# Sums of squares of query and key heads in two F32R parts, and cached keys dealt out anew

**Trace summary.** One profiled execution on the slowest core, in us unless ns is written; L12 is line 12 of the kernel. 1 busy time (PEld: TensorE's weight loads), 2 busy tenths in 40 slices (PEclk: granted clock), 3 DMA queues, 4 the chain that ended last, 5 costly groups with the idle time before them and its releaser, 6 DMA issues.

```text
span 2373.3 us, 47751 instructions
## 1 busy us (share of the span) xinstructions
PE 2347.7 (99%) x19984; PEld 2322.4 (98%) x19984; DVE 1745.9 (74%) x2169; ACT 1135.4 (48%) x1664; POOL 397.4 (17%) x396
## 2 busy tenths in 40 slices
PE   8999999999999989999999999999999999999999
PEld 7999999999999989999999999999999999999999
DVE  6369987784655698887878787888888888876333
ACT  6333434344423555555555555554646464645221
POOL 0011211122102300303030303030303030313000
PEclk9999999999999999999999999999999999999999
DMA  5255867665424533939392939283838384786223
GB/s 216 89 189 194 301 231 270 221 210 174 153 91 127 184 104 103 197 107 197 107 196 101 197 107 195 101 188 107 188 117 179 118 179 125 174 182 238 95 89 108
DMA packets 135735, 382.63 MB, mean 161 GB/s; under 512 B 14042, under 2 KB 58458, under 8 KB 126818
## 3 DMA queue, kind: packets, MB, share of 16 engines
q1 hardware_dynamic: 72594, 285.16, 34.6%
q0 software_dynamic: 62640, 94.28, 20.8%
q10 hardware_dynamic: 288, 0.14, 0.0%
HBM read 309.18 MB, written 73.55 MB: 161 GB/s over the span
## 4 chain that ended last, share of the span: by engine, by line
PE 90%; DVE 7%; ACT 1%; DMA 1%; issue 1%; SPq 0%; DVEq 0%; ACTq 0%
PE out_ps L1995 22%; PE tok_mix L2250 16%; PE pair_ps L2250 13%; PE out_ps L2323 10%; PE out_ps L2234 9%; PE out_ps L2250 8%; PE pair_ps L2323 5%; PE tok_mix L2323 2%; PE pair_ps L2034 1%; DVE dot_s L1445 1%; PE out_ps L2128 1%; DVE k_ring L1444 1%; DVE w_lo L1413 1%; DMA w_raw<-w_units 1%; DVE op_lo L1892 1%
## 5 line engine op out<-in xcount | busy, mean ns | idle before, releaser
L1995 PE MATMUL out_ps<-x_hi,w_hi 128*128 128x260 f32 x1792 | 377.1, 292 | 9.7 <-DVE w_lo L1540 7.8
L1184 ACT ACTIVATE w_hi<-w_sum 128x1024 fp32r<-128x1024 f32 (+1 forms) x252 | 215.4, 855 | 306.2 <-DVE w_sum L1701 211.0
L1995 PE MATMUL out_ps<-x_hi,w_lo 128*128 128x260 f32 x1792 | 361.7, 283 | 0.0
L1995 PE MATMUL out_ps<-x_lo,w_hi 128*128 128x260 f32 x1792 | 361.2, 283 | 0.0
L1184 ACT ACTIVATE w_hi<-w_raw 128x1024 fp32r<-128x1024 f32 (+1 forms) x306 | 261.5, 866 | 136.6 <-PE out_ps L2234 102.4
L1689 DVE TENSOR_TENSOR w_lo<-w_sum,w_hi 128x1024 fp32r<-128x1024 f32 (+1 forms) x252 | 244.4, 970 | 110.3 <-ACT w_hi L1184 109.7
L893 POOL DMA_DIRECT2D h_dram<-staging x110 | 151.8, 1541 | 917.6 <-DVE staging L1850 899.2
L2250 PE MATMUL tok_mix<-op_hi,w_lo 128*128 128x260 f32 x1056 | 298.1, 282 | 0.0
L2250 PE MATMUL tok_mix<-op_lo,w_hi 128*128 128x260 f32 x1056 | 297.5, 282 | 0.0
L2250 PE MATMUL tok_mix<-op_hi,w_hi 128*128 128x260 f32 x1056 | 297.1, 281 | 0.3 <-DVE w_lo L1689 0.3
L1995 PEld LDWEIGHTS out_ps<-x_hi,w_hi 128*128 128x128 f32 x1792 | 279.0, 189 | 18.4 <-issue 14.8
(11 more groups left out here) (329 smaller groups left out, 6015.4 us busy)
## 6 DMA issues: line engine op xcount, KB each, us to landing
w_raw<-w_units SPq DMA_DIRECT2D x239, 512.0 KB, 4.0
w_raw<-w_units SPq DMA_DIRECT2D x57, 1024.0 KB, 4.9
w_fifth<-w_units SPq DMA_DIRECT2D x58, 512.0 KB, 3.7
h_dram<-staging POOLq DMA_DIRECT2D x110, 260.0 KB, 7.0
k_ring<-cache_k SPq DMA_DIRECT2D x50, 512.0 KB, 5.4
v_ring<-cache_v POOLq DMA_DIRECT2D x43, 512.0 KB, 5.2
h_dram<-part POOLq DMA_DIRECT2D x50, 260.0 KB, 6.6
acc<-cache_v POOLq DMA_DIRECT2D x21, 512.0 KB, 5.4
```

The costliest lines, as they stand in the source:

```text
L1184: act.activation(dst, src, ACT.Copy).then_inc(hi_done, 1)
L1995: mm = pe.matmul(out_ps[:, 2 * (t % 2) + a, 0:HALF], w[:, u % 2, cols], x[:, a * HALF:(a + 1) * HALF], start=first and n == 0, stop=last a ...
```

**Starting point.**

- median of 3 runs: 2373.78 us (2373.34 to 2375.7)
- profiled execution, its time / its span: 2374.94 / 2373.3 us
- TensorE busy: 2347.7 us, 99%
- VectorE busy: 1745.9 us, 74%
- ScalarE busy: 1135.4 us, 48%
- chain that ended last: PE 90%, DVE 7%, ACT 1%, DMA 1%, issue 1%
- ACT w_hi 128x1024 (L1184), mean: 855 and 866 ns
- DVE w_lo 128x1024 (L1689), mean: 970 and 1222 ns

**Reference program.**

```python
q = rmsnorm(q.reshape(B, L, SB_HEADS, HEAD_DIM), g_q)
k = rmsnorm(k.reshape(B, L, SB_HEADS, HEAD_DIM), g_k)
...
vc = layernorm(gelu(vc), sgu_ln_g, sgu_ln_b)                  # channel mix
mixed = einsum('hts,bcshd->bcthd', tril(w_s), chunks(vc)) + b
o_cm = gelu(u) * mixed
...
z = einsum('bqhd,bkhd->bhqk', q, k) * SCALE + bias            # stick breaking
log_keep = where(causal, log_sigmoid(-z), 0)
a = where(causal, exp(log_sigmoid(z) + cumsum_after(log_keep)), 0)
o_sb = einsum('bhqk,bkhd->bqhd', a, v)
```

**Patch.** The sums for the 16 query and key heads take the square in two F32R parts: ScalarE copies the square to a high part, VectorE subtracts it to get the low part, and TensorE does four F32R matmuls with ones in place of two F32 ones. The 8 sums of the channel mix stay as they were. The high part of the keys lies in memory that keep_hi used, so its copy waits until that has been read. In the units of the keys the sum moves from before block 6 (5 in the first) to before block 10. The 64 pages of cached keys, dealt out as 3 a unit in units 10 to 23 and 2 a unit from 24 to 34, are now 2 in odd and 3 in even units up to 23, and then 3 a unit (2 in unit 29) up to 33. One sample's cached values are taken in units 20 to 22 and not 19 to 22. K_WIDE, the first page that has only two slots in place of three, goes from 42 to 35.

```diff
-K_PER = (3, 2)
-K_WIDE = K_PER[0] * (U_KV - K_PERIOD)
+K_UNIT = [u for u in range(K_PERIOD, U_OUT) for _ in range(2 if u % 2 and u < U_KV or u == U_KV + 5 else 3)]
+K_WIDE = len([u for u in K_UNIT if u < U_KV])
...
-    return K_PERIOD + j // K_PER[0] if j < K_WIDE else U_KV + (j - K_WIDE) // K_PER[1]
+    return K_UNIT[j]
...
-V_UNIT_PAGES = ((0, 16, (3, 3, 2)), (1, 19, (2, 2, 2, 2)), (2, 23, (3, 3, 2)), (3, 26, (3, 3, 2)),
+V_UNIT_PAGES = ((0, 16, (3, 3, 2)), (1, 20, (3, 3, 2)), (2, 23, (3, 3, 2)), (3, 26, (3, 3, 2)),
...
                 act.activation(sq[:, :], src, ACT.Square).then_inc(sq_done, 1)
+                if n < HEADS or n >= 2 * HEADS:
+                    if n > 2 * HEADS:
+                        act.wait_ge(later_ready, n - 2 * HEADS)
+                    elif n == 2 * HEADS:
+                        act.wait_ge(mixed, HEADS)
+                        act.wait_ge(cm_done, HEADS)
+                    act.wait_ge(sq_done, X_SQUARES + n + 1)
+                    act.activation(sq_hi(n)[:, :], sq[:, :], ACT.Copy).then_inc(sq_hi_done, 1)
...
+            def low_sq(n):
+                dve.wait_ge(sq_hi_done, split_before(n) + 1)
+                dve.tensor_tensor(sq_lo[:, :], sq[:, :], sq_hi(n)[:, :], ALU.subtract).then_inc(sq_lo_done, 1)
...
                 if u <= U_MLP:
+                    low_sq(t)
                     if u > 1:
                         low_w(u + 1, 0)
                         low_w(u + 1, 1)
...
                     if i:
                         exponents(i - 1)
+                    low_sq(2 * HEADS + i)
+                    if i:
                         if u - 1 in SUM_END:
                             weigh_sample(SUM_END.index(u - 1))
                         score_next()
...
+            def sum_split_head(n):
+                pe.wait_ge(sq_lo_done, split_before(n) + 1)
+                wait_free(pair_free, (ln_done, n + 1))
+                hi = sq_hi(n)
+                for x in (hi, sq_lo):
+                    for a in range(2):
+                        mm = pe.matmul(pair_ps[:, a, 0:HALF], ones_r[:, :], x[:, a * HALF:(a + 1) * HALF],
+                                       start=x is hi, stop=x is sq_lo)
+                mm.then_inc(ms_ready, 1)
...
-                    between[8] = lambda n=u - 1 if u > 2 else 0: sum_head(n)
+                    between[8] = lambda n=u - 1 if u > 2 else 0: sum_split_head(n)
...
-                    between[6 if i else 5] = lambda i=i: sum_head(2 * HEADS + i)
+                    between[10] = lambda i=i: sum_split_head(2 * HEADS + i)
...
                 if u == 2:
-                    sum_head(1)
+                    sum_split_head(1)
```

More of the change, by code:

```diff
@@ L216, in k_period, with k_split, k_scored @@
 def k_period(j):
-    return K_PERIOD + j // K_PER[0] if j < K_WIDE else U_KV + (j - K_WIDE) // K_PER[1]
-LAST_K = [k_period(PAGES * b + PAGES - 1) for b in range(SAMPLES)]
+    return K_UNIT[j]
+def k_split(pages):
+    firsts = [i for i, j in enumerate(pages) if i and j % PAGES == 0]
+    return min(firsts + [len(pages), K_MOST])
+def k_scored():
+    scored, waiting = {}, []
+    for u in range(K_PERIOD, U_OUT):
+        pages = waiting + [j for j in range(N_PAGES) if k_period(j) == u]
+        n = k_split(pages)
+        scored |= {j: u for j in pages[:n]}
+        waiting = pages[n:]
+    return scored
+K_SCORED = k_scored()
+LAST_K = [K_SCORED[PAGES * b + PAGES - 1] for b in range(SAMPLES)]
 SUM_END = [p + 1 + (p + 1) % 2 for p in LAST_K]
@@ L366, in build @@
         with ExitStack() as mixer:
-            sq = sb("sq", [P, TOK], where=mixer)
+            with ExitStack() as plain_sq:
+                sq = sb("sq", [P, TOK], where=plain_sq)
+            sq_lo = sb("sq_lo", [P, TOK], F32R, where=mixer)
             sb_r = sb("sb_r", [P, TOK], where=mixer)
@@ L387, in build @@
                 vg = sb("vg", [P, TOK], where=mlp)
-                ug = sb("ug", [P, TOK], where=mlp)
+                with ExitStack() as plain_ug:
+                    ug = sb("ug", [P, TOK], where=plain_ug)
+                q_sq_hi = sb("q_sq_hi", [P, TOK], F32R, where=mlp)
                 w_mix = sb("w_mix", [P, HEADS, P], where=mlp)
@@ L394, in build @@
                 soft = sb("soft", [P, CELLS], where=softening)
-            keep_hi = sb("keep_hi", [P, CELLS], F32R, where=mixer)
+            with ExitStack() as keeping:
+                keep_hi = sb("keep_hi", [P, CELLS], F32R, where=keeping)
+            k_sq_hi = sb("k_sq_hi", [P, TOK], F32R, where=mixer)
         with ExitStack() as ffn:
@@ L441, in o_s_ps, with split_before, sq_hi @@
             return out_ps[:, 2 * ((tiles_before(u + 1) - 1) % 2) + 1, HALF:HALF + HEADS]
+        def split_before(n):
+            return min(n, HEADS) + max(n - 2 * HEADS, 0)
+        def sq_hi(n):
+            return k_sq_hi if n >= HEADS else q_sq_hi
         def raw_slot(slot):
@@ L529, in build @@
         sq_done = sem("sq_done")
+        sq_hi_done = sem("sq_hi_done")
+        sq_lo_done = sem("sq_lo_done")
         gelu_done = sem("gelu_done")
@@ L690, in _ @@
                 while u >= K_PERIOD - 1 and next_k < N_PAGES and \
-                        (k_before(next_k) is None or k_period(k_before(next_k)) <= u):
+                        (k_before(next_k) is None or K_SCORED[k_before(next_k)] <= u):
                     load_k(next_k)
@@ L1563, in _ @@
                 pages = waiting + k_pages(u)
-                later_pages = [j for j in pages[1:] if j % PAGES == 0]
-                n_now = min(pages.index(later_pages[0]) if later_pages else len(pages), K_MOST)
+                n_now = k_split(pages)
                 pages, waiting = pages[:n_now], pages[n_now:]
```

**Predicted.** TensorE was taken to bound the query units and attention, handing over to VectorE in parts of the channel mix. The terms -8 + 2 - 4 + 2 = -8 us gave 2366 us, between 2357 and 2374, with 0.70 for faster.

**Outcome.** Slower: a run takes 0.87% more time than it did.

The kernel takes 2395.5 us (2394.32 to 2396.66, 4 runs) against 2374.48 us before: 1.0087 times the time, 95% interval 1.0075 to 1.0098. It is slower by 21 us. The profiled execution's span is 2392.7 us, against 2373.3.

The account below looks back on a forecast made before the run.

Parts of the forecast that it names:

- Four F32R matmuls in place of two F32 ones give back 0.41 to 0.66 us a sum, about 8 us in 16: Query and key heads' sums: four F32R matmuls take 0.48 us against 0.89 to 1.14 us plain, giving about 8 us.
- All of it in stretches where TensorE sets the pace: The 16 split sums: their whole gain of about 8 us falls where TensorE sets the pace.
- the sum late enough to hide the copy and the subtraction: Everywhere but the end of unit 2: the sum comes late enough in its unit to hide ScalarE's copy and VectorE's subtraction.
- Two us lost at unit 2: End of unit 2, head 1's sum: copy and subtraction join the path, unit 3's first weights split behind them; 2 us more.
- Four us back in the channel mix: Channel mix: seven pages, 17 us of VectorE work, leave; TensorE's own work nearly fills the stage, so only 4 us back.
- One page more a unit, about 90% of VectorE, 2 us of waits: Attention: one page more per unit of about 17 us; keep's low part comes just as wanted, 2 us of waits charged.
- The way to the other side: Attention: keep's low part or masked weights some 2 us late in eight heads, 16 us, about 2380 us; slower given 0.13.

**Why the prediction was wrong.**

The prediction was 2366 us, faster; measured were 2395.5 us. The main cause is the new dealing of the cached keys in the attention. Keep is a head's table of log_keep; VectorE makes its low part in a value unit, and TensorE's suffix sum near the start of the next unit needs it. The value units 26, 30 and 32 now score 4, 3 and 4 pages in place of 2 each, VectorE works through all but the first of them between keep and its low part, and TensorE waits 7.92, 2.60 and 7.57 us for it, 18.1 us in all. With the new dealing alone, and plain sums, the kernel took 2394.89 us; with the same 29 late pages, the same two slots and the split sums, but one page in each of those three units, it took 2373.74 us. The second edit moved pages in all units from 24 to 34; that what counts is the pages between keep and its low part is read from TensorE's waits, which grow with them in every run that leaves VectorE's order as it was: at most 0.2 us with none or one page there, 1.4 to 2.6 us with two, 4.3 to 5.2 us with three whose loads were not waited for, and 7.6 to 7.9 us with three and a wait for a load. Beside that, the kernel's lead of 9.2 us at the end of unit 22 was gone by the end of unit 25, where late loads held VectorE and TensorE waited 2.78 us for the last channel head and 4.41 us for the first key head.

- **Four F32R matmuls in place of two F32 ones give back 0.41 to 0.66 us a sum, about 8 us in 16: right, at the lower end.** Query sums went from 0.88 to 0.48 us, and with the split sums and the old dealing the key heads after the first ran 0.41 us shorter each. The range was read from two sums of the channel mix, the longer of which took 1.14 us. Two F32 matmuls (four records in the trace) take 0.88 us and four F32R ones 0.48, so one F32 matmul costs 3.7 times an F32R one of the same 260 columns. The Trainium skill says on the page "FP8 and Floating Point Precision", under "TensorE Precision Notes", that true FP32 makes four passes through the array; the 3.7 measured here is near that.
- **"All of it in stretches where TensorE sets the pace", and the sum late enough to hide the copy and the subtraction: wrong at one head.** In unit 25 the low part of the first key head stands on VectorE's list behind the mix's work, a page and the next weights' split. With the split sums and the old dealing TensorE waited 5.47 us there, and the kernel took 2374.56 us, nothing gained; with that head's sum put back to plain F32 before block 5 it took 2367.79 us.
- **Two us lost at unit 2: too high.** There the chain passes through the copy, the subtraction and the weight split, but the split sums' lead in the query units is 2.5 us where eight sums of 0.40 us give 3.2, so at most 0.7 us were lost.
- **Four us back in the channel mix: more than that at first, then lost.** With the new dealing and plain sums the kernel was 6.3 us ahead at the end of unit 22. But the third slot ends with page 34 now, and in unit 24 VectorE stood 5.94 us before page 35's load while the last channel head waited. When VectorE did not wait for late pages, the kernel was 9.6 us ahead at unit 24 and not 5.2; both leads hold the 2.5 us of the query sums.
- **One page more a unit, about 90% of VectorE, 2 us of waits: the step that failed.** The waits for keep's low part alone were 18.1 us. The charge was read from an average share. In units 26 and 27 VectorE was busy 34.28 us of 44.8, and still TensorE waited for it: what counts is what stands between keep and its low part. Nor was it one page more a unit: no sample starts behind another's pages, and so three a unit became 4, 3, 1, 4, 3, 1, 4, 4 in units 26 to 33.
- **The way to the other side** that was named (keep's low part 2 us late in each of eight heads, with three pages through two slots, 2380 us) has the mechanism that happened, but in three heads with up to 7.92 us, and the kernel took 15 us more than that. It was held to be the less likely case.
- **Loads and order act together.** With the 29 late pages left out, and VectorE's work on them done on rows already there, so that no load was waited for, the kernel took 2380.2 us: 15.3 us less. With keep's low part moved ahead of the pages it took 2389.29 us: the waits moved to the low part of the next square, 9.5 us in the units after those three. A third slot in the attention was not tried; what it would give stays open.

**What to carry to other kernels.**

When filler work is moved to an engine with idle time, do not look at its busy share but at its list: count what stands between an operand that another engine made and the result that a third one waits for, item by item in the unit with the most filler, with the load that the last item needs. Deal filler to the units where nothing is wanted soon, and work out the dealing that the rules of order really give. A saving on the engine that sets the pace is only safe where the new input (here the low part) is ready at its worst place, and one bad place can cost as much as all others bring.

**What the runs showed of the hardware.**

A wait of TensorE can cost more than its length. The 7.92 us wait was followed by a stretch at the lower of the two clock levels, 1.2 GHz, as the windows of the kernel after show (clock is the third number from the end, 1.00 being 2.4 GHz):

```profile
397.90:400.60 2.70, 2.64 (x10) 2.45 (x11) 2.63 (x6) 0.64 (x1) 0.00 (x0) 0.50 0.89 240
...
471.00:476.00 5.00, 4.82 (x38) 4.73 (x39) 4.90 (x7) 1.28 (x2) 0.00 (x0) 1.00 0.90 251
```

The low half of the suffix sum took 2.72 us (397.96 to 400.68) and the next 12 matmuls 1.96 us, where they took 1.55 and 1.49 us in the kernel before: 1.6 us beside the wait. After the wait of 2.60 us, in the second row, the clock stayed at 1.00. Length alone does not decide it: in the same kernel the wait of 2.78 us that ended at 342.41 was followed by a clock of 0.52 (343.4 to 346.4), and in the kernel before one of 2.53 us that ended at 317.80 by 0.56 (318.5 to 321.5). The Trainium skill, on the page "TensorE: Matmul & The Clock Gate" under "What's actually happening", says that the throttled state is the default and activity releases it; the first row agrees with that, since the clock was back at 0.99 from 401.5 to 404.5.
